# Changing the ring of weight panels, the form of the modulation panels and the order of the first blocks in a hybrid mLSTM and pooling layer

## The chip, the cores and the metric

The kernel is one program that runs on all 8 cores of a Trainium2 chip, each with its own rows of the output and without an exchange between cores. The metric is the device time of the slowest core in microseconds (us). A change of 2% or less counts as no change.

## The reference

One layer over 2048 latent tokens (a grid of 32 rows of 64) and 256 context tokens, 1024 channels, everything fp32. Cut to what matters here:

```python
mod = silu(c) @ ada_w + ada_b             # shift, scale, gate: 3 x 1024; the same with c_ctx for the context
h = rmsnorm(x, norm_w) * (1 + scale) + shift
q, k, v, o, z_m, gates, p, z_p, g = split(h @ in_w)
h_m = bi_mlstm(q, k, v, gates)            # 4 heads of 256, both directions, started from the context's state
y_m = (headnorm(h_m) * sigmoid(o) * silu(z_m)) @ branch_m_w
a = box_mean(p, w, both grid axes) - p    # windows w = 2, 4, 8, 16 for 4 groups of 128 channels
y_p = (einsum(a, pool_w) * pool_scale * silu(z_p)) @ branch_p_w
x = x + gate * ((sigmoid(g_m) * y_m + sigmoid(g_p) * y_p) @ out_w)
out = rmsnorm(x, final_norm_w)
```

## The kernel before

**Split products.** Each fp32 operand of the large products is split into a high half (an fp32r rounding, written by ScalarE) and a low half (the raw value minus the high half, written by VectorE or POOL). TensorE forms three products for each pair: high by high, low by high, high by low (`three`, L541 to L543).

**Panels and their ring.** All weights and token blocks come in panels of 1 MB (128 x 2048), in the order of the list `PANELS`, by SyncE's queue (`panel_in`). A panel of the ring has one of two raw places, two high places and two low places (48 KB a partition). `ahead(n)` on ScalarE writes the high halves of all panels up to n, on VectorE or POOL the low halves; ScalarE waits in `slot_free` until TensorE is done with the panel two before, and a raw place is loaded again once both halves of the panel in it are made. The first six panels have places of their own.

**The head.** Four "scale" panels (`ada` 4 to 7) are multiplied by silu(c) and silu(c_ctx): 4 columns of a high and a low half by L580 (8 matmuls of 128x256) and L582 (8 more) for each panel. Their rows are turned into columns (L589) and give `modA` = (1 + scale) * norm_w, by which ScalarE scales the high half of each token block (L944) and VectorE its low half (L1189). Then five blocks of 256 tokens go by, in `G_ORDER` = 5, 6, own, 0, 1: the core's own tokens and the neighbours that its pooling windows reach. Of each, gates are projected (`gates`), then the parts of p that the windows need, with `pst` as their place. The two `wp` panels are the weights of p. The four "shift" panels come after blocks 6 and own (`SHIFT_AFTER`). The squares of a block (L961, ScalarE) are folded three times on POOL (L1763, L1765), summed by TensorE with a column of ones (`norm_sums`), and VectorE forms the inverse root for 256 columns at a time (`rb`, L1273). POOL multiplies the parts by it (`scale_parts`). `scale_own` (L1209) multiplies the own block, loaded again as `xl` 0, by modA and rb; `hl` is its modulated form, split (ScalarE, then VectorE L1184).

**Projections.** `zp`, `q` (4 heads) and `k` (4 heads) of the own block follow. `mixed`, POOL's pooled result, is multiplied by pool_w (`mix`) ahead of the third head of k. k's result is the matrix qh/ql (q times the weights of k, so that all blocks can be scored from their raw channels).

**S stage.** For each of nine blocks (`S_ORDER`, context first), four tiles `s` of 128 x 512: 24 matmuls each. The first four blocks have gates, squares and norms too (`GATED`). Ahead of the first block stand the rows of q that come from the shift: `qbr` (L735), then `qbb` (4 tiles, L743), read by ScalarE (L1025, L1029). Behind blocks 0 and 1 come the `adag` panels (the gate third of ada_w), two each, with ScalarE's high halves `oh` and POOL's low halves `ol`.

**Then** gp, bp, o, z, the Y stage, v, gm, bm and out. The V stage's `lo` is POOL's. PSUM tiles go through five banks in the order of one list (`TILES`); each engine reads its tiles in that order. Two more banks, 5 and 7, take the norm sums in turn.

Of the kernel before, what the change touches and what calls it, by code (L numbers as in the profile page):

```python
# [24 lines left out]
P = 128  # L25
# [37 lines left out]
G_ORDER = [5, 6, B_OWN, 0, 1]  # L63
# [26 lines left out]
def f32(ap):  # L90
# [4 lines left out]
SHIFT_AFTER = {6: SHIFT[:2], B_OWN: SHIFT[2:]}  # L95
# [7 lines left out]
PANELS = ([("ada", n) for n in SCALE] + [("xg", 5)] + [("wp", n) for n in (1, 0)] + [("xg", 6)]  # L103
          + [("ada", n) for n in SHIFT[:2]] + [("xg", B_OWN)] + [("ada", n) for n in SHIFT[2:]] + [("xg", 0), ("xg", 1), ("xl", 0)]
# [13 lines left out]
def own_place(n):  # L118

    kind, i = PANELS[n]  # L120
    return kind in ("xl", "wp", "adag") or kind == "ada" and i in SHIFT


RING = [n for n in range(NP) if not own_place(n)]
SLOT = {n: i % 2 for i, n in enumerate(RING)}
LAST_IN_SLOT = dict(zip(RING[2:], RING))

# [12 lines left out]
def count_low_halves():  # L140

    no, made = [], {True: 0, False: 0}
    for n in range(NP):
        made[on_pool(n)] += 1
        no.append(made[on_pool(n)])
    return no


LO_NO = count_low_halves()
# [7 lines left out]
def s_tiles(b):  # L157

    return [(c, n) for n in range(2) for c in range(2)] if b == S_ORDER[-1] else [(c, n) for c in range(2) for n in range(2)]


def list_tiles():

    tiles = [(("ada", n), "a") for n in SCALE]
    for b in G_ORDER:
        tiles.append((("gate", b), "a"))
        tiles += [(("p", b, g), "v") for g in range(PG) if pool_part(b, g)]
        tiles += [(("ada", n), "a") for n in SHIFT_AFTER.get(b, [])]
# [7 lines left out]
    tiles += [(("qbr", n), "a") for n in range(2)] + [(("qbb", j, n), "a") for j in (1, 0) for n in range(2)]  # L176
    for b in S_ORDER:
        for c, n in s_tiles(b):
            tiles.append((("s", b, c, n), "v"))
            if c == n == 0 and b in GATED:  # L180
                tiles.append((("gate", b), "a"))
        tiles += [(("adag", n), "a") for n in ADAG_AFTER.get(S_ORDER.index(b), [])]
# [40 lines left out]
LAST_TILE = last_tiles()  # L223


def build_program():
# [43 lines left out]
    ring = [at(f"raw{n}", PLACES + 8 * KB * n, [P, PAN]) for n in range(2)]  # L270
    first = [at(f"first{n}", SREG + 8 * KB * n, [P, PAN]) for n in range(4)]
    raw = ring + first + [ring[n % 2] for n in range(6, NP)]
    hi = [at(f"hi{n}", PLACES + 8 * KB * (2 + n), [P, PAN], FP32R) for n in range(2)]
    lo = [at(f"lo{n}", PLACES + 8 * KB * (4 + n), [P, PAN], FP32R) for n in range(2)]
# [6 lines left out]
    sh = [[at(f"sh{r}{n}", SREG + 16 * KB * n + 8 * KB * r, [P, PAN], FP32R) for n in range(2)] for r in range(2)]  # L281
# [16 lines left out]
    ol = [at(f"ol{n}", a, [P, PAN], FP32R) for n, a in enumerate((SREG + 8 * KB, SREG + 24 * KB, SREG + 8 * KB, MISC))]  # L298
# [11 lines left out]
    qbr = late("qbr", 13 * KB, [4, 2, 512])  # L310
# [17 lines left out]
    wpl = at("wpl", QREG + 16 * KB, [P, 2, 2, KT, P], FP32R)  # L328
    pst = [at(f"pst{g}", QREG + 32 * KB + 4 * PWID * sum(PROWS[:g]), [P, PROWS[g], PWID]) for g in range(PG)]
# [59 lines left out]
    mt = at("mt", QREG + 61 * KB + 512, [P, KT, 4])  # L389
# [3 lines left out]
    c_in = sem("c_in"); cols_in = sem("cols_in"); ident_in = sem("ident_in"); late_in = sem("late_in"); raw_in = [sem(f"raw_in{n}") for n in range(4)]  # L393
    first_in = [sem(f"first_in{n}") for n in range(6)]
# [5 lines left out]
    squared = sem("squared"); sq_step = sem("sq_step"); sq_summed = sem("sq_summed"); r_summed = sem("r_summed")  # L400
    r_ms = sem("r_ms"); r_root = sem("r_root"); r_made = sem("r_made"); r_masked = sem("r_masked"); p_scaled = sem("p_scaled")
# [44 lines left out]
    def halves(n):  # L446
# [6 lines left out]
        if kind == "ada" and i in SHIFT:  # L453
            return sh[0][i % 2], sh[1][i % 2]
# [10 lines left out]
    with es, nc.Block() as block:  # L465

        @block.sync
        def _(sp):
            def panel_in(n):
                if n < 6:  # L470
                    sp.dma_start(raw[n][:, :], source(n)).then_inc(first_in[n], 16)
                    return
                for a in range(2):
                    m = n - 2 if n >= 8 else n - 6
                    whole = PANELS[m][0] in ("xg", "xs", "xl")
                    high_done(sp, m, 1 if whole else a)
                    low_done(sp, m, 1 if whole else a)
                    if has_squares(m):
                        sp.wait_ge(squared, SUM_NO[PANELS[m][1]] + 1)
                    sp.dma_start(part(raw[n], a), source(n)[:, a * HALF:(a + 1) * HALF]).then_inc(raw_in[2 * (n % 2) + a], 16)  # L480
# [4 lines left out]
            for n in range(1, 6):  # L485
                panel_in(n)
            for dst, s in ((ones[:, :], ones_d), (wg[:, :, :], wg_d.rearrange("p (a b) -> p a b", a=KT)),
                           (pick[:, :, :], pick_d.rearrange("p (a b) -> p a b", a=HEADS))):
                sp.dma_start(dst, s).then_inc(c_in, 16)
            for n in range(6, NP):  # L490
                panel_in(n)
                if n == 8:
# [1439 lines left out]
```

## Time and profile before

| | us |
|---|---|
| median of 3 runs | 971.86 |
| lowest and highest run | 967.53 and 987.78 |
| span of the profiled execution, slowest core | 955.5 |
| spans of all 8 cores in it | 945.1 to 955.5 |
| TensorE matmuls busy | 842.7 (88%) |
| VectorE busy | 603.1 (63%) |
| POOL busy | 335.3 (35%) |
| ScalarE busy | 299.1 (31%) |
| DMA queue of the panels | 28.9% of 16 engines |

PE is TensorE's matmuls, DVE VectorE, ACT ScalarE, SP SyncE. The span is what the hardware profiler saw between the first and the last instruction of the slowest core (core 1); the run's device time is a little longer. Bracketed in a row of a timeline or of groups is the idle time ahead of an instruction and what ended it. Instructions with one line and shape that follow each other are one row with their count.

### The profile page before, as it was taken

What the parts mean: (1) busy time and instruction counts of PE and PEld (TensorE: products, weight loads), DVE (VectorE), ACT (ScalarE), POOL (GpSimd) and SP (SyncE); (2) the same over time, 40 slices, a digit from 0 to 9 for tenths busy, and PEclk for the clock granted to TensorE, in tenths of its full rate; (3) what the DMA queues carried; (4) which work ended last, traced back from release to release, by engine and by line L of the source; (5) the groups of instructions that cost most, each with busy time, mean ns of one, the idle gap of its engine ahead of it and who ended that gap; (6) DMA issues with size and microseconds to landing.
All of it is one profiled execution on the core that took longest, in us unless ns stands there. A gap on an engine that the chain in (4) does not pass through costs nothing.

```text
span 955.5 us, 13737 instructions; the slowest of 8 cores (945.1 to 955.5 us)
## 1 busy us (share of the span) xinstructions
PE 842.7 (88%) x4774; PEld 719.8 (75%) x4774; DVE 603.1 (63%) x897; ACT 299.1 (31%) x433; POOL 335.3 (35%) x174
## 2 busy tenths in 40 slices
PE   3488879889999999999859899799988999896995
PEld 2387779766878888888757799678867888786985
DVE  4656757751142324787996857898898886655443
ACT  4644335455241201112422234021122112345331
POOL 1302649413521000002566523244534453344331
PEclk9679779999999979999879978899999999998998
DMA  8473244532321111011414422211103111233541
GB/s 269 132 222 100 78 127 131 159 114 89 94 84 45 45 45 45 3 53 56 139 60 133 133 88 89 88 46 44 45 1 133 44 46 45 85 94 132 176 133 45
DMA packets 24172, 88.08 MB, mean 92 GB/s; under 512 B 2852, under 2 KB 3496, under 8 KB 23208
## 3 DMA queue, kind: packets, MB, share of 16 engines
q1 hardware_dynamic: 24104, 87.20, 28.9%
q8 instruction: 40, 0.66, 0.3%
q14 instruction: 28, 0.23, 0.1%
HBM read 86.14 MB, written 1.05 MB: 91 GB/s over the span
## 4 chain that ended last, share of the span: by engine, by line
PE 67%; DVE 15%; issue 7%; ACT 6%; DMA 3%; POOL 2%; DVEq 0%; ACTq 0%; SPq 0%; POOLq 0%
PE bank L541 19%; PE bank L543 19%; PE bank L542 19%; DMA raw<-w_wp 2%; DVE lo L1189 1%; PE bank L830 1%; ACT hi L954 1%; POOL lo L1750 1%; DVE lo L1197 1%; ACT hi L944 1%; DVE acc L1452 1%; PE bank L580 1%; POOL plo L1853 1%; PE bank L582 1%; PE bank L754 1%
## 5 line engine op out<-in xcount | busy, mean ns | idle before, releaser
L1750 POOL TENSOR_TENSOR lo<-raw,hi 128x1024 fp32r<-128x1024 f32 x64 | 167.9, 2644 | 313.5 <-ACT hi L954 313.5
L541 PE MATMUL bank<-qh,hi 128*128 128x512 f32 (+1 forms) x512 | 184.9, 361 | 15.4 <-POOL lo L1750 15.4
L543 PE MATMUL bank<-qh,lo 128*128 128x512 f32 (+1 forms) x512 | 182.4, 356 | 0.0
L541 PE MATMUL bank<-phi,hi 128*128 128x512 f32 x288 | 115.0, 399 | 13.9 <-DVE lo L1197 6.2
L541 PEld LDWEIGHTS bank<-qh,hi 128*128 128x128 f32 x512 | 103.9, 203 | 30.6 <-issue 19.3
L954 ACT ACTIVATE hi<-raw 128x1024 fp32r<-128x1024 f32 x102 | 102.4, 1050 | 74.3 <-PE bank L543 58.1
L543 PE MATMUL bank<-phi,lo 128*128 128x512 f32 x288 | 113.9, 395 | 0.0
L542 PE MATMUL bank<-plo,hi 128*128 128x512 f32 x288 | 113.8, 395 | 0.0
L542 PE MATMUL bank<-ql,hi 128*128 128x512 f32 x288 | 113.6, 395 | 0.0
L543 PEld LDWEIGHTS bank<-qh,lo 128*128 128x128 f32 x512 | 103.2, 201 | 11.8
L1648 DVE SCALAR_TENSOR_TENSOR yacc<-bank,modA,yacc 128x512 f32<-128x512 f32 x128 | 93.8, 744 | 26.8 <-PE bank L543 24.9
L1853 POOL TENSOR_TENSOR plo<-sst,phi 128x2048 fp32r<-128x2048 f32 x9 | 41.4, 4600 | 104.1 <-ACT phi L1078 104.1
L541 PEld LDWEIGHTS bank<-phi,hi 128*128 128x128 f32 x288 | 55.1, 191 | 30.2 <-issue 19.1
L1189 DVE SCALAR_TENSOR_TENSOR lo<-raw,modA,hi 128x256 fp32r<-128x256 f32 x104 | 52.2, 571 | 36.0 <-ACT hi L944 36.0
L1197 DVE TENSOR_TENSOR lo<-raw,hi 128x1024 fp32r<-128x1024 f32 x38 | 64.1, 1725 | 15.0 <-ACT hi L954 15.0
L1467 DVE SCALAR_TENSOR_TENSOR sst<-bank,rtok,qb 128x512 f32<-128x512 f32 x32 | 23.5, 747 | 74.8 <-PE bank L543 74.7
L542 PE MATMUL bank<-qh,hi 128*128 128x256 f32 x224 | 68.6, 306 | 0.0
L1763 POOL TENSOR_TENSOR sq<-sq 128x1024 f32<-128x1024 f32 (+1 forms) x18 | 35.0, 1947 | 85.9 <-ACT sq L961 84.6
L543 PEld LDWEIGHTS bank<-phi,lo 128*128 128x128 f32 x288 | 55.1, 191 | 11.8
L542 PEld LDWEIGHTS bank<-ql,hi 128*128 128x128 f32 x288 | 55.2, 192 | 11.1
L542 PEld LDWEIGHTS bank<-plo,hi 128*128 128x128 f32 x288 | 55.2, 192 | 11.2
L944 ACT ACTIVATE hi<-raw,modA 128x256 fp32r<-128x256 f32 x104 | 43.1, 497 | 61.6 <-PE bank L543 37.7
(315 smaller groups left out, 1732.4 us busy)
## 6 DMA issues: line engine op xcount, KB each, us to landing
raw<-xT SPq DMA_DIRECT2D x32, 512.0 KB, 4.4
raw<-xS SPq DMA_DIRECT2D x18, 512.0 KB, 3.9
raw<-wada SPq DMA_DIRECT2D x16, 512.0 KB, 4.7
raw<-w_q SPq DMA_DIRECT2D x8, 512.0 KB, 4.7
raw<-w_k SPq DMA_DIRECT2D x8, 512.0 KB, 4.6
raw<-w_gp SPq DMA_DIRECT2D x8, 512.0 KB, 4.3
raw<-w_o SPq DMA_DIRECT2D x8, 512.0 KB, 4.2
raw<-w_z SPq DMA_DIRECT2D x8, 512.0 KB, 3.8
```

The source lines that it names most:

```text
L541: pe.matmul(out, wh, xh, start=start, stop=False)
L542: pe.matmul(out, wh, xl, start=False, stop=False)
L543: return pe.matmul(out, wl, xh, start=False, stop=stop)
L944: ops = [act.activation(cut(hi[SLOT[n]])[:, :, k, :], x[:, :, k, :], ACT.Identity, scale=modA[:, k, j:j + 1]) for k in range(KT)]
L954: ops.append(act.activation(part(halves(n)[0], a), part(raw[n], a), ACT.Copy))
L1189: ops = [dve.scalar_tensor_tensor(out=cut(lo[SLOT[n]])[:, :, k, :], in0=x[:, :, k, :], scalar=modA[:, k, j:j + 1], in1=f32(cut(hi[SLOT[n]] ...
L1197: ops.append(dve.tensor_tensor(l, part(raw[n], a), f32(h), ALU.subtract))
L1467: read(("s", b, c, n), dve.scalar_tensor_tensor(out=sst[:, 2 * b + c, t], in0=out[:, :], scalar=rtok[:, 2 * b + c:2 * b + c + 1], in1=(qbc ...
L1648: read(key, dve.scalar_tensor_tensor(out=yacc[s], in0=out[:, :], scalar=a, in1=yacc[s], op0=ALU.mult, op1=ALU.add))
L1750: pool.tensor_tensor(part(l, a), part(raw[m], a), f32(part(h, a)), ALU.subtract).then_inc(split_lo_p, 1)
L1763: pool.tensor_tensor(s5[:, :, 0:k, :], s5[:, :, 0:k, :], s5[:, :, k:2 * k, :], ALU.add).then_inc(sq_step, 1)
L1853: pool.tensor_tensor(plo[:, 2 * b:2 * b + 2, :], sst[:, 2 * b:2 * b + 2, :], f32(phi[:, i % 2]), ALU.subtract).then_inc(p_lo, 1)
```

## The change

- **Ring.** Three slots of 16 KB in the same 48 KB. A slot has a raw place and a high place; the low half is written over the raw panel. A raw place can only be loaded again when TensorE is done with the panel three before (by halves, with the semaphore `half_used`), and ScalarE no longer waits for a free slot. `ada`, `wp` and `adag` have places of their own (`adag` in the places of `ol`).
- **Modulation panels.** `ada` 0 to 7 are no longer split: 8 fp32 matmuls with 2 columns each (`modulate_rows`). `adag` stays split.
- **Order.** `G_ORDER` is own, 6, 0, 5, 1, all four shift panels after block 0.
- **Norms.** VectorE folds the squares of the five blocks of the head, POOL still those of the four gated ones. Inverse roots are formed for 2 columns (`rtok`), spread by two fp32 matmuls against the identity (`spread_norms`), masked, and multiplied in when `pst` is written. POOL waits with the last steps of its first pooling group until the last square sum is made.
- **Shift rows of q** move behind the third s tile of the first S block: s(0,0), s(1,0), `qbr`, `qbb` of 1, gates, s(0,1), s(1,1), gates to tokens, `qbb` of 0. There the tile's pair is (128 tokens, 512 columns).

```diff
-G_ORDER = [5, 6, B_OWN, 0, 1]
+G_ORDER = [B_OWN, 6, 0, 5, 1]
-SHIFT_AFTER = {6: SHIFT[:2], B_OWN: SHIFT[2:]}
+SHIFT_AFTER = 0
-SLOT = {n: i % 2 for i, n in enumerate(RING)}
-LAST_IN_SLOT = dict(zip(RING[2:], RING))
+SLOT = {n: i % NSLOT for i, n in enumerate(RING)}
+BEFORE_IN_SLOT = dict(zip(RING[NSLOT:], RING))
@@ SyncE, panel_in
+                if own_place(n):
+                    if kind == "ada" and i in SHIFT:
+                        sp.wait_ge(tile_done, TILE_NO["ada", SCALE[i]] + 1)
+                    elif kind == "adag":
+                        free = {0: ("q", HEADS - 1), 1: ("k", HEADS - 1, 3), 2: ("adag", 0)}
...
-                    high_done(sp, m, 1 if whole else a)
-                    low_done(sp, m, 1 if whole else a)
+                        elif a == 0 and m in HALF_NO:
+                            sp.wait_ge(half_used, HALF_NO[m])
+                        else:
+                            sp.wait_ge(tile_done, last_of_half(m, a) + 1)
@@ TensorE
+                for k in range(KT):
+                    mm = pe.matmul(two(out[0:2, 0:T]), scn[:, k, :], cut(raw(PAN_NO["ada", n]))[:, :, k, :], start=k == 0, stop=k == KT - 1)
-                if SUM_ORDER[i] in HALO:
-                    mm = pe.matmul(bk[:, 0:T], ones[:, :], sqs[i % 2][:, :], start=True, stop=True)
+                for c in range(2):
+                    mm = pe.matmul(bk[:, c * P:(c + 1) * P], rtok[:, 2 * b + c:2 * b + c + 1].broadcast_to([P, P]), ident[:, :], start=True, stop=True)
@@ TensorE, S stage
+                    if i == 0:
+                        if (c, n) == (1, 0):
+                            shift_rows_of_q()
+                            shift_rows_spread(1)
+                            gates(b, p, xh, xl)
+                        elif (c, n) == (1, 1):
+                            gates_to_tokens(SUM_NO[b])
+                            shift_rows_spread(0)
@@ ScalarE, S stage
+                if i == 0:
+                    for n in range(2):
+                        act.activation(qbr[:, n, :], tile_ready(act, ("qbr", n))[0:4, :], ACT.Copy).then_inc(tile_read["a"], 1)
+                    shift_rows_spread(1)
+                    gate_rows(b)
+                    shift_rows_spread(0)
                 ahead(PAN_NO["xs", S_ORDER[min(i + 1, NB - 1)]])
@@ VectorE, parts
+                    read(("p", b, g), dve.tensor_tensor(pst[g][:, at_:at_ + nr, 8:8 + GRID_W], grid(out[:, a * GRID_W - c0:(a + nr) * GRID_W - c0]),
+                                                        grid(r[:, a * GRID_W:(a + nr) * GRID_W]), ALU.mult))
@@ POOL, pooling
+                if g == 0:
+                    squares_summed(pool, len(G_ORDER) - 1)
```

Two places where the order of instructions moved. In a row, `hi_51` is a place (its number tells places apart), and in brackets are the semaphores waited for. The first place is ScalarE from the shift rows of q to the high half of the second S block. Before:

```order
L1025 ACTIVATE qbr<-bank 4x512 [waits tile_done] x2
L1029 ACTIVATE qbc<-bank 128x512 [waits tile_done] x2
L1029 ACTIVATE qb<-bank 128x512 [waits tile_done] x2
L994 ACTIVATE rtok<-rtok 128x2 [waits r_ms]
L954 ACTIVATE oh_73<-raw_44 128x1024 [waits raw_in2]
L954 ACTIVATE oh_73<-raw_44 128x1024 [waits raw_in2,raw_in3]
L954 ACTIVATE oh_74<-raw_43 128x1024 [waits raw_in0]
L954 ACTIVATE oh_74<-raw_43 128x1024 [waits raw_in0,raw_in1]
L944 ACTIVATE hi_49<-raw_44,modA 128x2x128 [waits raw_in2,raw_in3,tile_done]
L944 ACTIVATE hi_49<-raw_44,modA 128x2x128 x7
L961 ACTIVATE sq<-raw_44 128x2048 [waits sq_summed]
L986 ACTIVATE growt<-bank 32x256 [waits gates_turned,tile_done]
```

The same place now:

```order
L1055 ACTIVATE rtok<-rtok 128x2 [waits r_ms]
L1104 ACTIVATE qbr<-bank 4x512 [waits tile_done] x2
L1088 ACTIVATE qbc<-bank 128x512 [waits tile_done] x2
L1050 ACTIVATE growt<-bank 32x256 [waits gates_turned,tile_done]
L1088 ACTIVATE qb<-bank 128x512 [waits tile_done] x2
L1028 ACTIVATE oh_72<-adag_raw_80 128x1024 [waits tile_done,place_in27]
L1028 ACTIVATE oh_72<-adag_raw_80 128x1024 [waits place_in27]
L1028 ACTIVATE oh_73<-adag_raw_81 128x1024 [waits tile_done,place_in28]
L1028 ACTIVATE oh_73<-adag_raw_81 128x1024 [waits place_in28]
L1015 ACTIVATE sq<-raw_45 128x2048 [waits raw_in4,raw_in5,sq_summed_p]
L1021 ACTIVATE hi_51<-raw_45,modA 128x2x128 x8
```

The reads of `qb`, which wait for tiles at the end of the first S block, now stand ahead of `oh`, of the squares and of the high half of the second block. The squares now come before that high half.

The second place is VectorE at the end of the head, around the scaling of `xl` 0 (L1209 before, L1274 now). Before:

```order
L1209 SCALAR_TENSOR_TENSOR raw_44<-raw_44,modA,rb 128x2x128 x7
L1242 COPY mt<-bank 128x32 [waits row_turned]
L1244 TENSOR_TENSOR mt<-mt 128x8x2 [waits mod_made]
L1246 TENSOR_TENSOR mt<-mt,cols 128x8x2 [waits mod_made]
L1302 COPY modB<-mt 128x16 [waits mod_made]
L1303 CAST bcat<-mt 128x8x2
L1305 TENSOR_TENSOR bcat<-mt,bcat 128x8x2 [waits mod_made]
L1286 COPY pst_110<-bank 128x64 [waits tile_done]
L1286 COPY pst_111<-bank 128x3x64 [waits tile_done]
L1286 COPY pst_112<-bank 128x4x64 [waits tile_done]
L1286 COPY pst_112<-bank 128x3x64 [waits tile_done]
L1184 SCALAR_TENSOR_TENSOR hl_56<-raw_44,modB,hl_55 128x256 [waits mod_made,split_hi]
```

Now:

```order
L1321 TENSOR_TENSOR sq<-sq 128x2x512 [waits squared,r_summed]
L1321 TENSOR_TENSOR sq<-sq 128x2x256 [waits sq_step_v]
L1323 TENSOR_TENSOR sqs_106<-sq 128x256 [waits sq_step_v]
L1254 SCALAR_TENSOR_TENSOR lo_47<-raw_44,modA,hi_50 128x2x128 [waits split_hi]
L1254 SCALAR_TENSOR_TENSOR lo_47<-raw_44,modA,hi_50 128x2x128 x3
L1254 SCALAR_TENSOR_TENSOR lo_47<-raw_44,modA,hi_50 128x2x128 [waits split_hi]
L1254 SCALAR_TENSOR_TENSOR lo_47<-raw_44,modA,hi_50 128x2x128 x3
L1347 TENSOR_SCALAR rb_halo<-bank,cols 128x256 [waits r_spread]
L1329 TENSOR_SCALAR rtok<-bank 128x2 [waits r_masked,r_summed]
L1357 TENSOR_TENSOR pst_117<-bank,rb_halo 128x4x64 [waits tile_done]
L1335 RECIPROCAL rtok<-rtok 128x2 [waits r_root]
L1274 SCALAR_TENSOR_TENSOR raw_45<-raw_45,modA,rb 128x2x128 [waits raw_in4,raw_in5,r_masked]
```

`raw_44` before and `raw_45` now hold `xl` 0. The three folds of the last block and its low half (L1254) now stand right ahead of the scaling, and between them the inverse root, the mask and the first parts of the last block; the shift's `modB` and `bcat`, which stood behind the scaling, are now made before those folds.

## Rows read from the trace of the kernel before

**Rows 1.** The page, busy time of the engines and granted clock in 40 slices.

```profile
PE 842.7 (88%) x4774; PEld 719.8 (75%) x4774; DVE 603.1 (63%) x897; ACT 299.1 (31%) x433; POOL 335.3 (35%) x174
...
PEclk9679779999999979999879978899999999998998
```

**Rows 2.** Windows of core 1: stretch, length, busy time (instructions) by engine, clock, DMA.

```profile
0.00:133.66 133.66, 90.38 (x600) 76.97 (x601) 80.29 (x128) 60.14 (x101) 36.32 (x34) 0.81 0.49 149
133.66:175.68 42.02, 39.18 (x294) 38.52 (x295) 31.95 (x23) 19.54 (x23) 39.01 (x28) 0.92 0.51 160
175.68:205.40 29.72, 26.31 (x204) 25.93 (x204) 21.81 (x33) 18.56 (x30) 3.00 (x5) 0.94 0.41 137
205.40:247.92 42.52, 39.26 (x161) 25.90 (x162) 8.16 (x17) 16.11 (x26) 18.21 (x10) 0.92 0.32 99
247.92:252.01 4.09, 4.09 (x37) 3.05 (x36) 0.75 (x1) 0.48 (x2) 0.00 (x0) 1.00 0.01 4
252.01:955.50 703.49, 643.43 (x3482) 549.46 (x3481) 460.11 (x696) 184.22 (x254) 238.72 (x100) 0.94 0.24 75
```

**Rows 3.** Timeline of PE, 7 to 27: start, duration, line, operation, count, [idle before].

```profile
12.44 1.87 PE L580 MATMUL bank<-hi,sc 128*4 128x256 f32 x8 [12.44 <-DVE lo L1197]
...
20.04 1.09 PE L580 MATMUL bank<-hi,sc 128*4 128x256 f32 x8 [0.89 <-DVE lo L1197]
```

**Rows 4.** DMA issues: KB of each and median us from issue to landing.

```profile
raw<-xT SPq DMA_DIRECT2D x32, 512.0 KB, 4.4
...
first<-xT SPq DMA_DIRECT2D x1, 1024.0 KB, 17.4
```

**Rows 5.** Timeline of DVE, 22 to 54.

```profile
20.86 2.36 DVE L1197 TENSOR_TENSOR lo<-first,hi 128x1024 fp32r<-128x1024 f32 x2 [0.97 <-ACT hi L954]
28.50 0.23 DVE L1234 CAST wgs<-wg_s 128x128 fp32r<-128x128 f32 x1 [5.28 <-DMA pick<-pick]
...
29.96 0.17 DVE L1252 SCALAR_TENSOR_TENSOR modA<-mt,cols 128x16 f32<-128x16 f32 x1
32.10 3.27 DVE L1189 SCALAR_TENSOR_TENSOR lo<-first,modA,hi 128x256 fp32r<-128x256 f32 x8 [1.97 <-ACT hi L944]
```

**Rows 6.** Timeline of PE, 507 to 517.

```profile
509.15 3.62 PE L827 MATMUL bank<-acc,pick 128*4 128x256 f32 x16
```

**Rows 7.** Timeline of POOL, 30 to 50.

```profile
44.34 4.12 POOL L1763 TENSOR_TENSOR sq<-sq 128x1024 f32<-128x1024 f32 x2 [2.56 <-ACT sq L961]
48.59 0.73 POOL L1765 TENSOR_TENSOR sqs<-sq 128x256 f32<-128x256 f32 x1
```

**Rows 8.** Timeline of DVE, 100 to 117.

```profile
102.51 1.75 DVE L1273 RECIPROCAL rb<-rb 128x256 f32<-128x256 f32 x1 [0.71 <-ACT rtok L994]
...
104.20 9.35 DVE L1189 SCALAR_TENSOR_TENSOR lo<-raw,modA,hi 128x256 fp32r<-128x256 f32 x8
113.48 3.24 DVE L1209 SCALAR_TENSOR_TENSOR raw<-raw,modA,rb 128x256 f32<-128x256 f32 x8
```

**Rows 9.** Timeline of PE, two waits of the projections.

```profile
185.07 0.55 PE L541 MATMUL bank<-qt,hi 128*128 128x256 f32 x1 [3.40 <-DVE lo L1197]
...
208.66 3.57 PE L735 MATMUL bank<-qh,bcat 128*4 128x512 f32 x8 [3.26 <-DVE ql L1349]
```

**Rows 10.** Timeline of ACT, 205 to 253.

```profile
221.50 0.60 ACT L1029 ACTIVATE qb<-bank 128x512 f32<-128x512 f32 x1 [0.26 <-PE bank L743]
...
223.69 3.89 ACT L954 ACTIVATE oh<-raw 128x1024 fp32r<-128x1024 f32 x4
234.33 3.32 ACT L944 ACTIVATE hi<-raw,modA 128x256 fp32r<-128x256 f32 x8 [6.75 <-DMA raw<-xT]
237.55 1.91 ACT L961 ACTIVATE sq<-raw 128x2048 f32<-128x2048 f32 x1
```

**Rows 11.** Timeline of POOL, 220 to 250.

```profile
224.87 9.44 POOL L1750 TENSOR_TENSOR ol<-raw,oh 128x1024 fp32r<-128x1024 f32 x4 [14.69 <-ACT oh L954]
```

**Rows 12.** Timeline of ACT, 800 to 820.

```profile
813.63 2.01 ACT L954 ACTIVATE hi<-raw 128x1024 fp32r<-128x1024 f32 x2 [6.28 <-PE bank L543]
```

More of the change, by code:

```diff
@@ L118, in own_place, with is_split @@
 def own_place(n):
-    kind, i = PANELS[n]
-    return kind in ("xl", "wp", "adag") or kind == "ada" and i in SHIFT
+    return PANELS[n][0] in ("ada", "wp", "adag")
+NSLOT = 3
 RING = [n for n in range(NP) if not own_place(n)]
-SLOT = {n: i % 2 for i, n in enumerate(RING)}
-LAST_IN_SLOT = dict(zip(RING[2:], RING))
+SLOT = {n: i % NSLOT for i, n in enumerate(RING)}
+LOAD_NO = {n: i // NSLOT + 1 for i, n in enumerate(RING)}
+BEFORE_IN_SLOT = dict(zip(RING[NSLOT:], RING))
+HALVED = ("zp", "q", "gp", "o", "z", "v", "gm", "bm", "out")
+HALF_NO = {n: i + 1 for i, n in enumerate(n for n in range(NP) if PANELS[n][0] in HALVED)}
+def is_split(n):
+    return PANELS[n][0] != "ada"
 def has_squares(n):
@@ L179, in list_tiles @@
             tiles.append((("s", b, c, n), "v"))
-            if c == n == 0 and b in GATED:
+            if b == S_ORDER[0]:
+                if (c, n) == (1, 0):
+                    tiles += [(("qbr", j), "a") for j in range(2)] + [(("qbb", 1, j), "a") for j in range(2)] + [(("gate", b), "a")]
+                elif (c, n) == (1, 1):
+                    tiles += [(("qbb", 0, j), "a") for j in range(2)]
+            elif c == n == 0 and b in GATED:
                 tiles.append((("gate", b), "a"))
@@ L223, with last_of_half @@
 LAST_TILE = last_tiles()
+def last_of_half(n, a):
+    kind, b = PANELS[n]
+    if kind == "xs":
+        return max([TILE_NO["s", b, a, j] for j in range(2)] + ([TILE_NO["gate", b]] if b in GATED else []))
+    return TILE_NO["bp", b, a] if kind == "bp" else LAST_TILE[n]
 def build_program():
@@ L428, in build_program, with raw @@
     GATE_COL = 320
-    VECTORS_IN, TABLES_IN = 16 * 3, 16 * 5
+    VECTORS_IN, TABLES_IN = 16 * 4, 16 * 4
+    def raw(n):
+        kind, i = PANELS[n]
+        return {"ada": lambda: first[i % 4], "wp": lambda: wp_raw[i], "adag": lambda: adag_raw[i]}.get(kind, lambda: ring[SLOT[n]])()
     def high_done(e, n, a=1):
-        e.wait_ge(split_hi, 2 * n + a + 1)
+        e.wait_ge(split_hi, 2 * (HI_NO[n] - 1) + a + 1)
     def low_done(e, n, a=1):
@@ L669, in _ @@
[L669 to L679 removed]
+                if i:
+                    spread_norms(i)
+                parts_ = [g for g in range(PG) if pool_part(b, g)]
@@ L1251, in _ @@
-            modulation(len(SCALE), bank[5][:, 4 * KT:], 0, V_ADA + KT)
-            dve.scalar_tensor_tensor(out=modA[:, :, :], in0=mt[:, :, 0:2], scalar=1.0,
+            dve.wait_ge(row_turned, len(SCALE))
+            dve.tensor_tensor(mt[:, :, :], bank[5][:, 0:2 * KT].rearrange("p (f j) -> p f j", j=2),
+                              cols[:, V_ADA + KT:V_ADA + 2 * KT].unsqueeze(2).broadcast_to([P, KT, 2]), ALU.add).then_inc(mod_made, 1)
+            dve.wait_ge(mod_made, 1)
+            dve.scalar_tensor_tensor(out=modA[:, :, :], in0=mt[:, :, :], scalar=1.0,
@@ new lines, in mean_squares, with inverse_roots, norms @@
+            def mean_squares(i):
+                b = SUM_ORDER[i]
+                dve.wait_ge(r_summed, i + 1)
+                dve.tensor_scalar(rtok[:, 2 * b:2 * b + 2], bank[(5, 7)[i % 2]][:, T:T + 2], 1.0 / D, EPS, ALU.mult, ALU.add).then_inc(r_ms, 1)
+            def inverse_roots(i):
+                b = SUM_ORDER[i]
+                dve.wait_ge(r_root, i + 1)
+                dve.reciprocal(rtok[:, 2 * b:2 * b + 2], rtok[:, 2 * b:2 * b + 2]).then_inc(r_made, 1)
+            def norms(i):
+                mean_squares(i)
+                inverse_roots(i)
```

454 lines of the change are left out of this document (219 added, 235 removed).

## The prediction

> **What bounds the kernel now.** I read the page first: TensorE's matmuls are busy for 842.7 of the 955.5 us [rows 1], the granted clock is low in the first slices and 0.9 to full later, so what can be won is idle time of TensorE, most of it early. The windows then show where it lies [rows 2]. Up to the first product of zp at 133.66 TensorE is busy for 90.38 us, 43.3 idle, at a mean clock of 0.81. In zp and q it idles 2.8 of 42.02 us, in k 3.4 of 29.72, in the shift rows and the first S block 3.3 of 42.52. The short stretch behind that block (the first two `adag` tiles) has no gap at all: 4.09 of 4.09. From there to the end 60.1 of 703.49 us are idle, and there `ahead` keeps its place, so I take those waits over, all but one of the V stage. The last view is the timeline, read engine by engine, to see which wait ends last at each gap.
>
> All sums are against the profiled execution, 955.5 us. The median of the runs is 971.86, 16.4 above it; I add these 16.4 at the end.
>
> **The head, fp32 modulation panels.** TensorE waits 12.44 us for the first panel, its high half and its low half [rows 3]. Without the split I take away the part of low half (2.36 a panel, so 1.18 a half) and of high half that lies behind the landing, and put the first matmul at 9. A panel now costs 8 fp32 matmuls of 256 columns. The nearest row is a group with 4 stationary columns, 16 records for 8 matmuls, 3.62 us at full clock [rows 6]; the old pair costs 2 x 1.09 at full clock, 1.87 + 1.91 at the start [rows 3]. I take 3.62 for 2 columns too: 8 x (3.62 - 2.18) = +11.5. The bounds are 2.18 (no more than now) and 7.24 (half clock, as the first row of [rows 3] is slower than the second). In return VectorE loses eight pairs of low halves of 2.36 [rows 5] and ScalarE as many high halves, and `modA`, which now comes at 29.96 behind a wait of 5.28 for the last small table [rows 5], comes at about 27.3: SyncE now issues that table one panel earlier, and the turned rows of the fourth panel are what is left to wait for.
>
> **The head, norms.** The five inverse roots of 256 columns (0.42 + 1.75 each, [rows 8]) leave VectorE; TensorE loses the sums of 256 columns and gains two small fp32 products a block, about -2 in all. VectorE gains the folds: 1024, 512 and 256 columns. By 2.36 for two operations of 1024 columns [rows 5] that is about 2.2 (up to 2.6 with the waits between), against 4.12 + 0.73 on POOL [rows 7]. The cover is that VectorE has just lost more than it gains.
>
> **The head, summed.** TensorE's work: 90.38 + 11.5 - 2 = about 100. Its idle time: 9 at the start; 2.5 for `modA` and the first high half; 1.8 for the low halves of `wp`; 4.5 for the fold of the last block, because ScalarE's square (1.91, [rows 10]) stands behind the copy of the gates there, and the last block's norm sum waits for the fold; 8 for the end chain on VectorE. That chain is low half (3.27), scaling (3.24), `hl` (3.27), then half of zp's low half. Together 26, so zp would start at 126 against 133.66.
>
> But the end chain has company. POOL may finish its first pooling group once the last fold is made, and that fold now stands right ahead of this chain in VectorE's order. All of the pooling, 39.01 us in 28 instructions where it lies now beside zp and q [rows 2], then starts beside three groups of eight two-input instructions. What this does is in [rows 8]: eight such instructions take 9.35 us at 104.20 while POOL folds and scales, the same count 3.24 at 113.48 when it rests. So +6.1 a group, 18.3 for three, less 2.5 that my 8 us of end chain already hold: +15.8. The bounds are nothing and 24 x 1.39 = 33. zp then starts at 141.6, **+7.9**.
>
> The Trainium skill ("SBUF — State Buffer", section "Who interferes with whom") says that a VectorE instruction with two SBUF inputs and a GpSimd instruction that reads SBUF exclude each other, and that the loser blocks for the whole instruction. That speaks against this change more than the row does, as pooling instructions are longer than those beside 104.20; it is the rival "one for one" below, whose time is worked out there without it.
>
> **zp, q and k.** With POOL's pooling over before q ends, the low halves of VectorE run alone, and `mixed` is there when k wants it. The 2.8 idle of zp and q goes, with some clock: **-3.5**. The 3.40 in front of k's fourth product (VectorE's low half, behind the late `mixl` [rows 9]) goes: **-3.4**. If the pooling ended later than about 164, this gain would be gone.
>
> **First S block.** The 3.26 wait for `ql` ahead of `qbr` [rows 9] goes, as s(0,0) and s(1,0) give cover. In return the sum of squares of the context waits for POOL's folds (up to 4.85, [rows 7]) and a tile for its bank (2): **-1**, between -3.3 and +2.
>
> **Behind the first S block.** The order of ScalarE shows it: the reads of `qb` now stand ahead of `oh`, `sq` and the next high half. They wait for the last tiles of the block, so nothing for what follows can start before. Counting from the end of those tiles: `qb` 0.7, `oh` 3.89, square 1.91, half of the high half 1.7 [rows 10] make 8.2. POOL's four low halves `ol` take 9.44, 2.36 each [rows 11], from 1.8 on, then the folds 4.12 + 0.73. VectorE's low half of the next block starts at 8.2 and lies beside all this; it ends at 8.2 + 9.35 = 17.6 by [rows 8], 18.6 if it meets the longer `ol`. VectorE's evictions of s(0,1) and s(1,1) (0.75 each, [rows 2]) are queued behind that low half, and the second `adag` tile needs the bank of s(0,1). So that tile starts at about 19.3 and takes 2, and the next s tile starts at about 21.3 instead of 4.09: **+17**. The lower bound is 10 (only POOL's `ol` and folds, 1.8 + 9.44 + 4.85 less what the tiles cover), the upper 20 (with a colder clock after the gap). Before, the same work was hidden: ScalarE made `oh` at 223.69 and POOL `ol` at 224.87 [rows 10, 11], under the block's matmuls, which end at 247.92.
>
> **Ring.** The load of a panel is now issued when TensorE is done with the panel three before. It lands 4.4 us later [rows 4] (17.4 for a whole panel in the crowded start, where nothing is loaded a second time), and a panel carries 5.9 us of matmuls or more, two panels deep: no cost; uncovered, it would be 4.4 a panel. SyncE's queue puts two waits ahead of token panels (`adag` 1 behind k, `adag` 2 behind the tile of `adag` 0); the panels behind them are needed a block later, about 10 us of slack. A gain is one wait of ScalarE for a slot, 6.28 us at 813.63 [rows 12], of which TensorE feels a part: **-1.5** (0 to -4).
>
> **Sum.** +7.9 - 3.5 - 3.4 - 1 + 17 - 1.5 = +15.5. Span 971.0, time 987.4.
>
> **Rivals.**
> 1. *One for one* (ends slower). POOL always has an instruction waiting, so each of the 24 instructions of the end chain waits for one whole pooling instruction. Their mean is 39.01 / 28 = 1.39 [rows 2], which holds waits of its own; [rows 8] give 6.1 / 8 = 0.76. With 1.1 the price is 26 instead of 18.3: 995.1, 2.4% slower. For it: the slow group of [rows 8] is slow throughout. Against: some of the chain falls into pauses of VectorE, in which POOL gets on alone. It decides from about 0.93 us an instruction.
> 2. *One price is missing.* Either the pooling does not meet the end chain (it waits for its first mult until the last fold, and could come later): 987.4 - 15.8 = 971.6. Or the tail costs +3 instead of +17, if `ol` and folds were ready: 973.4. Against the second stands the order, which allows no earlier start.
> 3. *Both are missing*, and the head has no 9 us of idle time in its middle and end (zp at 117): -16.7 - 3.5 - 3.4 - 1 + 3 - 1.5 = -23.1, 948.8. For it: VectorE and ScalarE lose about 20 us of work each in the head.
> 4. *The clock does not rise under the fp32 panels.* Both levels occur: 1.2 GHz in the first row of [rows 3], 2.4 in the second. If the four shift panels run at the lower, they cost 4 x 3.62 more: 1001.9. Against: the group of [rows 6], fp32 with few columns, ran at the full clock behind full work.
>
> **Chances.** The sum as forecast 0.38 (own range 978 to 996), one for one 0.20, one price missing 0.22, both missing 0.12, clock 0.08. About 2% either way (952.4 to 991.3) is what a measurement of this kernel can tell from no change. Slower by more than that: most of the first rival, all of the fourth and a quarter of the forecast, 0.33. Faster: most of the third, 0.10. Within: 0.57. The range 955 to 1001 leaves out most of the third and the upper half of the fourth, with a little of the first, about 0.17.
>
> **What would show it.** `modA` at about 27; in the three eight-instruction groups of the end chain 9 us or more where POOL pools, 3.3 where it rests; zp's first product at about 142 (126 if the pooling misses the chain, 117 if the third rival holds); no wait for `mixl` in k; a gap of TensorE of 14 to 18 us between the `qb` tiles and the second block, ended by VectorE or POOL; the fp32 group of a panel at 3.6 us; ScalarE without its wait ahead of the high half of v 1. The forecast is wrong if the later stages, which I leave as they are, change: the ring would then have cost or brought something that no row here shows.

## The result and the profile after

| | before | after |
|---|---|---|
| undisturbed runs, first chip | 967.53 to 971.86 us | 979.58 and 980.55 us |
| median of all six runs | 970.94 | 1007.27 |
| ratio of the undisturbed runs, first chip | | 1.0107 (1.0074 to 1.0140) |
| ratio on a second chip | | 1.0195 (1.0170 to 1.0219) |
| span of the profiled execution | 955.5 | 977.7 |

Four of the six runs of the changed kernel fell on a die with a lower clock, which is why the median of all lies so far above the other two; everything below goes by undisturbed runs. The change makes the kernel slower by 1 to 2%: on the first chip that is less than the 2% that counts as a change, on the second the interval reaches beyond it. The forecast was 987.4 us, +15.5 us on the profiled execution.

The page of the changed kernel:

```profile
span 977.7 us, 13397 instructions; the slowest of 8 cores (959.2 to 977.7 us)
PE 863.9 (88%) x4784; PEld 729.7 (75%) x4784; DVE 576.5 (59%) x883; ACT 277.4 (28%) x410; POOL 287.6 (29%) x146
```

VectorE, ScalarE and POOL have less work, 26.6, 21.7 and 47.7 us less, as meant. TensorE shows 21 us more, against 842.7 in [rows 1]. The windows of core 1, cut at the same places in the program as [rows 2], tell the stages apart (length; busy TensorE, weight loads, VectorE, ScalarE, POOL; clock; DMA):

```profile
0.00:137.10 137.10, 96.56 (x617) 73.09 (x617) 68.10 (x119) 45.08 (x84) 32.99 (x36) 0.85 0.47 147
137.10:174.37 37.27, 37.27 (x288) 37.27 (x289) 19.05 (x18) 13.75 (x16) 0.43 (x1) 0.92 0.63 178
174.37:199.79 25.42, 24.87 (x206) 24.49 (x204) 19.90 (x27) 19.03 (x30) 2.86 (x2) 1.00 0.47 154
199.79:245.50 45.71, 39.50 (x161) 26.24 (x160) 7.98 (x15) 6.74 (x12) 1.54 (x2) 0.93 0.14 46
245.50:268.10 22.60, 7.65 (x37) 4.61 (x37) 10.85 (x10) 10.12 (x16) 13.96 (x7) 0.58 0.43 127
268.10:977.70 709.60, 658.00 (x3481) 563.99 (x3481) 450.64 (x696) 182.68 (x253) 235.82 (x100) 0.90 0.24 74
```

| stretch | before | after | difference | forecast |
|---|---|---|---|---|
| head | 133.66 | 137.10 | +3.4 | +7.9 |
| zp, q | 42.02 | 37.27 | -4.8 | -3.5 |
| k | 29.72 | 25.42 | -4.3 | -3.4 |
| first S block | 42.52 | 45.71 | +3.2 | -1 |
| tail of it | 4.09 | 22.60 | +18.5 | +17 |
| the rest | 703.49 | 709.60 | +6.1 | -1.5 |

The +6.1 of the last line is one of the clock, not of the ring: core 1 has 0.90 there instead of 0.94, and 658.00 us of busy TensorE where core 3 of the same execution has 636.02. Core 3 has nearly the same clock before and after in that stretch, 0.94 and 0.95, and less busy time. Its window in the trace of before, then (whole lines, core 3) in that of after:

```profile
252.01:955.50 703.49, 642.15 (x3478) 548.21 (x3476) 459.70 (x695) 183.55 (x252) 238.61 (x100) 0.94 0.23 75
```

```profile
268.10:977.70 709.60, 636.02 (x3477) 544.29 (x3476) 453.57 (x694) 181.53 (x252) 238.25 (x100) 0.95 0.24 72
```

From the second block's first s tile to its last matmul core 3 takes 693.3 us before (251.1 to 944.4) and 683.5 after (266.4 to 949.9): 9.8 less. It is no exception: the eight cores take 688.7 to 693.5 before, and 682.1 to 687.1 in the changed kernel on the second chip.

Core 1 makes the head look cheaper than it is on most cores. The first product of zp starts at 126.8 to 133.7 before, core 1 the last of the eight, and at 134.7 to 137.4 after: by the medians, 128.7 and 136.5, it comes 7.8 us later. The second block's first s tile comes 19.8 us later (247.7 and 267.5).

What fills the head's end is in VectorE's timeline of the changed kernel:

```profile
104.17 7.00 DVE L1254 SCALAR_TENSOR_TENSOR lo<-raw,modA,hi 128x256 fp32r<-128x256 f32 x8
...
112.54 8.36 DVE L1274 SCALAR_TENSOR_TENSOR raw<-raw,modA,rb 128x256 f32<-128x256 f32 x8
...
122.86 12.42 DVE L1249 SCALAR_TENSOR_TENSOR hl<-raw,modB,hl 128x256 fp32r<-128x256 f32 x8 [1.03 <-ACT hl L1006]
```

These three groups answer to [rows 8]. Together they take 27.8 us; at 3.24 to 3.27 they would take 9.8. The price of the pooling beside them is 18.0 us, where the forecast put 18.3: 3.8, 5.1 and 9.2 for the three groups, not 6.1 for each. On TensorE the first product of zp waits for this chain, and the tail of the first S block shows its two waits:

```profile
137.10 0.55 PE L582 MATMUL bank<-hl,hi 128*128 128x256 f32 x1 [11.53 <-DVE lo L1262]
...
252.10 1.87 PE L621 MATMUL bank<-oh,sc 128*4 128x256 f32 x8 [6.60 <-POOL ol L1830]
...
264.02 1.87 PE L621 MATMUL bank<-oh,sc 128*4 128x256 f32 x8 [8.35 <-DVE sst L1545]
```

The two adag tiles that stood behind each other without a gap now stand 12 us apart. The fp32 panels, from the same timeline, answer to [rows 6]:

```profile
88.33 3.62 PE L638 MATMUL bank<-first,scn 128*2 128x256 f32 x16
```

Two stationary columns cost what four cost, 3.62 us at full clock. The first two panels took 8.9 us (9.64 to 18.57): up to 13.4 us their matmul records stand 0.43 us apart instead of 0.22, the lower of the two levels of the clock.

### The profile page after: what moved, and what is told of

Read it like the earlier page. It is cut to its first block, busy times and chain, and to the rows that moved or that the text cites. A ratio compares the mean times of both kernels' runs of the same rounds, so it can differ in the third digit from the quotient of the medians.

```text
span 977.7 us, 13397 instructions; the slowest of 8 cores (959.2 to 977.7 us)
## 1 busy us (share of the span) xinstructions
PE 863.9 (88%) x4784; PEld 729.7 (75%) x4784; DVE 576.5 (59%) x883; ACT 277.4 (28%) x410; POOL 287.6 (29%) x146
## 4 chain that ended last, share of the span: by engine, by line
PE 73%; DVE 13%; issue 5%; ACT 5%; DMA 1%; POOL 1%; DVEq 0%; ACTq 0%; SPq 0%; POOLq 0%
PE bank L582 21%; PE bank L583 20%; PE bank L584 20%; PE bank L638 3%; DVE lo L1254 2%; PE bank L897 2%; ACT hi L1028 1%; DVE raw L1274 1%; DVE acc L1529 1%; PE bank L810 1%; PE bank L678 1%; POOL lo L1830 1%; DVE lo L1262 1%; DMA ident<-ident 1%; DVE hl L1249 1%
## 5 line engine op out<-in xcount | busy, mean ns | idle before, releaser
L1830 POOL TENSOR_TENSOR lo<-raw,hi 128x1024 fp32r<-128x1024 f32 x64 | 164.6, 2594 | 315.5 <-ACT hi L1028 315.5
L582 PE MATMUL bank<-phi,hi 128*128 128x512 f32 x288 | 118.0, 410 | 11.1 <-DVE lo L1262 5.6
L583 PE MATMUL bank<-plo,hi 128*128 128x512 f32 x288 | 117.6, 408 | 0.0
L584 PE MATMUL bank<-phi,lo 128*128 128x512 f32 x288 | 117.4, 408 | 0.0
L584 PEld LDWEIGHTS bank<-qh,lo 128*128 128x128 f32 x512 | 106.5, 208 | 11.8
L1028 ACT ACTIVATE hi<-raw 128x1024 fp32r<-128x1024 f32 x98 | 98.0, 1048 | 24.5 <-DMA raw<-w_gp 10.3
L1254 DVE SCALAR_TENSOR_TENSOR lo<-raw,modA,hi 128x256 fp32r<-128x256 f32 x112 | 66.6, 667 | 43.2 <-ACT hi L1021 43.2
L582 PE MATMUL bank<-hl,hi 128*128 128x256 f32 x160 | 48.8, 305 | 17.3 <-DVE lo L1262 11.5
L1143 ACT ACTIVATE phi<-sst 128x2048 fp32r<-128x2048 f32 x9 | 17.2, 1915 | 138.7 <-DVE sst L1708 97.7
L1262 DVE TENSOR_TENSOR lo<-raw,hi 128x1024 fp32r<-128x1024 f32 x34 | 48.9, 1481 | 9.3 <-ACT hi L1028 9.3
## 6 DMA issues: line engine op xcount, KB each, us to landing
first<-wada SPq DMA_DIRECT2D x8, 1024.0 KB, 18.6
```

What stands on the lines that cost most here:

```text
L582: pe.matmul(out, wh, xh, start=start, stop=False)
L583: pe.matmul(out, wh, xl, start=False, stop=False)
L584: return pe.matmul(out, wl, xh, start=False, stop=stop)
L1028: ops.append(act.activation(part(halves(n)[0], a), part(raw(n), a), ACT.Copy))
L1254: ops = [dve.scalar_tensor_tensor(out=cut(lo[SLOT[n]])[:, :, k, :], in0=x[:, :, k, :], scalar=modA[:, k, j:j + 1], in1=f32(cut(hi[SLOT[n]] ...
L1262: ops.append(dve.tensor_tensor(l, part(raw(n), a), f32(h), ALU.subtract))
```

## The experiments

Each kernel is the changed one with the edit shown, unless it says otherwise, and each ratio is to the kernel before on the same chip. Landmarks are read from the traces of cores 0, 1, 3 and 7; a range is that over the four. The kernels ran on three further chips, on which the kernel before takes 954.6 to 955.8 us at the median; a difference to the changed kernel is one to its run below, in part on another chip.

**The changed kernel on a second chip.**

> The changed kernel as it is, beside the kernel before on the chip that runs the three below. All theories: ratio to before about 1.011, zp at 135 to 137, second block's first s tile at 266 to 268.

Ratio 1.0195 (1.0170 to 1.0219), not the expected 1.011: the intervals of the two chips do not meet, and why is open. zp starts at 136.0 to 137.0, the second block's tile at 267.3 to 269.7. All eight cores end within 959.8 and 965.3 us, at clocks of 0.919 to 0.923. The landmarks repeat the first trace; the comparisons below use this run.

**High halves ahead of the last reads of qb.**

```diff
                     gate_rows(b)
+                    ahead(PAN_NO["xs", S_ORDER[1]])
                     shift_rows_spread(0)
```

> The changed kernel, with one line more in ScalarE's first S block: the high halves of adag 0 and 1, the square and the high half of the second block are made before the last two reads of qb instead of behind them. Theory (the tail is a queue on ScalarE): the stretch from the last qbb tile to the second block's first s tile, 22.60 us in the changed kernel, shrinks to 4 to 6 us, so the span falls by 15 to 18 us; zp still starts at 137. Rival (POOL's ol and folds are the price wherever they stand, since POOL is slow): the stretch shrinks by less than 8 us. Rival (the change is paid elsewhere and the gap only shows it): the gap goes and the time stays within 5 us.

Ratio 1.0055 (1.0035 to 1.0074). The s tile of the second block starts at 251.1 to 254.6 instead of 267.3 to 269.7, with zp at the same place: 14 to 17 us. The stretch behind the `qbb` tiles is 7.4 to 8.3 us instead of 22.1 to 22.6, a little more than the 4 to 6 expected, and the median falls by 13.5 us, not 15 to 18; both rivals fall. ScalarE of this kernel (core 4):

```profile
232.88 3.89 ACT L1028 ACTIVATE oh<-adag_raw 128x1024 fp32r<-128x1024 f32 x4
236.68 1.90 ACT L1015 ACTIVATE sq<-raw 128x2048 f32<-128x2048 f32 x1
238.48 3.29 ACT L1021 ACTIVATE hi<-raw,modA 128x256 fp32r<-128x256 f32 x8
245.90 0.60 ACT L1088 ACTIVATE qb<-bank 128x512 f32<-128x512 f32 x1 [4.13 <-PE bank L799]
```

The same work is done 13 us earlier, under the block's matmuls. So the tail is a queue on ScalarE, and POOL's `ol` costs nothing where it has cover. About 14 of the tail's 18.5 us go away by one line; the gap left is 2.0 us, for VectorE's reading behind its low half.

**The second adag tile and its bank.**

```diff
-                    if (i, c, n) == (0, 1, 0):
+                    if (i, c, n) == (0, 1, 1):
                         ahead(PAN_NO["xs", S_ORDER[1]])
```

> The changed kernel, with VectorE's low half of the second S block put behind its readings of s(0,1) and s(1,1) instead of ahead of them. Theory (the second adag tile waits for the bank of s(0,1), and so for that low half): this tile, which starts at 264.0 with 8.35 us idle before it, starts at about 257 when POOL's last ol is made; the second block's first s tile then waits only for the low half itself (about 264) and starts 3 to 4 us earlier than 268. Rival (the bank is not what it waits for): its start stays within 1 us.

Ratio 1.0155 (1.0091 to 1.0219), too wide to tell from the changed kernel's 1.0195. The landmark is sharper: the second block's tile starts at 263.4 to 265.9, 3 to 4 us earlier. TensorE of core 2:

```profile
257.83 1.07 PE L621 MATMUL bank<-oh,sc 128*4 128x256 f32 x8 [1.25 <-POOL ol L1830]
...
264.57 0.98 PE L693 MATMUL bank<-ones,sqs 128*128 128x1 f32 x4 [4.76 <-DVE lo L1254]
```

The second adag tile starts with POOL's last `ol`, at 256.0 to 258.9 instead of 263.2 to 266.1, and the wait moves on to the low half itself, as the theory had it.

**POOL's pooling held back.**

```diff
             pool.wait_ge(late_in, TABLES_IN)
+            low_done(pool, PAN_NO["xl", 0])
             for g in range(PG):
                 pool_group(g)
```

> The changed kernel, with POOL's whole pooling held until VectorE has made the low halves of xl 0. Theory (one POOL instruction for each two-input instruction of VectorE): the three groups of eight at the end of the head fall from 7.00, 8.36 and 12.42 us to about 3.3 each, 18 us less, and zp starts at 119 to 121 instead of 137.10; pooling then lies beside zp and q, whose low halves slow down, and ends at about 160, before mix wants it. Span 12 to 17 us less. Rival (the end chain is long by its own dependences, the slow groups are waits for ScalarE): zp starts later than 130.

Ratio 1.0107 (1.0055 to 1.0159). zp starts at 119.1 to 121.0, 16 to 17 us earlier. VectorE of core 0:

```profile
104.02 3.25 DVE L1254 SCALAR_TENSOR_TENSOR lo<-raw,modA,hi 128x256 fp32r<-128x256 f32 x8
...
110.66 3.23 DVE L1274 SCALAR_TENSOR_TENSOR raw<-raw,modA,rb 128x256 f32<-128x256 f32 x8
...
116.35 3.25 DVE L1249 SCALAR_TENSOR_TENSOR hl<-raw,modB,hl 128x256 fp32r<-128x256 f32 x8
```

The same 24 instructions, on the same data, with POOL at rest: 9.7 us instead of 27.8. That shows the cause. But zp to the first s tile now takes 75 us instead of 68, since pooling runs beside zp and q and ends at 164.5: nearly half of the gain is given back there. The second block's tile comes 9 to 10 us earlier, and the median falls by 6.5 us, where 12 to 17 were expected.

**Both edits.**

> Both edits of the two kernels above. Theory: their gains add, since they lie in different stretches: 27 to 34 us less than the changed kernel, thus 17 to 24 us less than the kernel before, ratio to before 0.975 to 0.983. Rival (what the head gains is given back at k or the first S block, by a wait for mixed): less than 20 us below the changed kernel.

Ratio 0.9958 (0.9915 to 1.0000); by medians 22 us less than the changed kernel, where 27 to 34 were expected and less than 20 would have spoken for the rival. That is in between: the gains lie in different stretches, but the theory left out what comes back in zp and k.

**The pooling moved to where VectorE rests.** `mixed` shared its place with the squares, and so POOL's first group had to wait for the last fold. With a place of its own:

```diff
-    mixed = at("mixed", SREG + 32 * KB, [P, PG, T])
+    mixed = at("mixed", MISC, [P, PG, T])
@@ POOL
-                if g == 0:
-                    squares_summed(pool, len(G_ORDER) - 1)
...
+                if g == PG - 1:
+                    low_done(pool, PAN_NO["xl", 0])
```

and with the earlier high halves.

> The changed kernel with the earlier high halves on ScalarE (as in the first kernel of the first set) and with mixed in a place of its own, 4 KB that nothing else uses at that time: POOL then needs no wait for the last square sum, pools its first three groups between 63 and 100 us, where VectorE rests under the four fp32 shift panels, and only its last group is held until the low halves of xl 0 are made. Theory (the gain of moving the pooling was half given back in k, where mixed came 6 to 8 us late): zp at 119 to 121 as with the whole pooling held, and the first s tile at 186 to 189 instead of 195, so 6 to 9 us less than the kernel with both edits. Rival (k is held up by something else, such as the loads of the ring): the first s tile stays at 194 or later.

Ratio 0.9856 (0.9819 to 0.9892): 1.4% below the kernel before, less than what counts as a change but clear of noise, and 31 us below the changed one. zp starts at 119.0 to 121.5, the first s tile at 186.4 to 189.0, where it was 195.1 to 197.0 with both edits. POOL's third group (its first and last instruction) ran here:

```profile
86.43 1.87 POOL L1852 TENSOR_TENSOR pta<-pst 128x800 f32<-128x800 f32 x1
...
94.51 0.72 POOL L1878 TENSOR_TENSOR mixed<-mixed,pst 128x256 f32<-128x256 f32 x1
```

under the shift panels, in a time in which VectorE has nothing to do.

**The context block's halves earlier.** To this kernel:

```diff
                 for n in range(4):
+                    if (h, n) == (HEADS - 2, 2):
+                        ahead(PAN_NO["xs", S_ORDER[0]])
```

> The kernel above, and ScalarE makes the square and the high half of the context block ahead of the last two reads of k's third head instead of behind them. Theory (the first S block, which lost the cover of the shift rows, waits for this block's low half): TensorE's idle time ahead of the first norm sum of the S stage, 4.41 us in the changed kernel, falls to 0 to 2, about 3 us less than the kernel above. Rival (it waits for the reads of k instead): the wait moves to k and the time stays within 1 us.

Ratio 0.9822 (0.9795 to 0.9849); the interval overlaps that of the kernel above, and the medians, 3 us apart, settle nothing. By the trace the rival held in the main: on core 1 TensorE waits 3.23 us in k for `ql` and 1.18 at the norm sum, 4.4 in all, as much as the single wait of 4.36 there without the edit. On cores 0, 3 and 7 the two waits add up to 3.4 to 3.6 us, so about 1 us is gained.

```profile
185.17 0.55 PE L582 MATMUL bank<-qt,hi 128*128 128x256 f32 x1 [3.23 <-DVE ql L1429]
...
189.25 0.99 PE L693 MATMUL bank<-ones,sqs 128*128 128x1 f32 x4 [1.18 <-DVE lo L1257]
```

**The folds back on POOL.** Both `square_sums` of the five blocks and the semaphores that they raise move from VectorE to POOL, ahead of the pooling.

> One part undone alone: the changed kernel with the squares of the five head blocks folded on POOL again, all else as changed. Theory: a fold takes POOL 4.85 us instead of VectorE's 2.5 and runs against VectorE's low halves, and TensorE's norm sum waits for the last two: zp 2 to 6 us later than in the changed kernel. Rival (VectorE is the engine of the head's end chain, so taking the folds off it helps): zp earlier by 1 to 3 us.

Ratio 1.0231 (1.0200 to 1.0263), beside 1.0195 for the changed kernel on the same chip. zp starts at 140.5 to 142.7, 4 to 6 us later: folding on VectorE is a gain. TensorE's wait for the last fold is 7.00 us instead of 4.90.

**Half of the shift panels.** This kernel leaves out half of the channels of the shift.

```diff
-                for k in range(KT):
+                kn = KT // 2 if n in SHIFT else KT
+                for k in range(kn):
```

> The changed kernel with the four shift panels multiplied over half of the channels only (4 fp32 matmuls a panel instead of 8, so the shift is left half computed). Theory (the fp32 panels lie in the open on TensorE, 0.45 us a matmul): zp starts 16 x 0.45 = 7.2 us earlier, at 129 to 130, and the span falls by as much. Rival (VectorE's chain sets the end of the head whatever TensorE does): zp starts less than 3 us earlier.

Ratio 1.0107 (1.0071 to 1.0143); zp at 128.6 to 130.6, 6 to 8 us earlier. A shift panel costs 1.89 us for 4 matmuls, and all of it lies in the open. The median is 5.9 us below that of the changed kernel.

```profile
84.69 1.89 PE L639 MATMUL bank<-first,scn 128*2 128x256 f32 x8
```

**Two slots.**

```diff
-NSLOT = 3
+NSLOT = 2
```

> The changed kernel with two ring slots instead of three (32 of 48 KB used). It prices the three-slot ring, which the prediction put at -1.5 us for the V stage and at nothing elsewhere. Theory (with the low half in place, a third slot is what hides loading and splitting): every panel of the ring then waits for landing 4.4 us, high half and low half behind the last product of the panel two before, while one panel of matmuls covers 5.9 us: 2 to 3 us for each of some 60 panels, 100 to 200 us slower. Rival (the loads have slack): less than 30 us slower.

Ratio 1.0714 (1.0690 to 1.0738), between theory and rival: 50 us more than the changed kernel, so the third slot carries much, but a panel loses less than a microsecond on average, not 2 to 3. The head grows by 8 to 11 us, the part from the first Y product to the end by 24 to 29.

**The longest wait left.** To the kernel with `mixed` in its own place:

```diff
                     row_factors()
+                    ahead(PAN_NO["gp", 3])
                     own_weights(2)
```

> The kernel with mixed in its own place and the earlier high halves, and in addition ScalarE makes the high halves of gp 3 ahead of the exponentials of own weights 2 and 3. It aims at the longest wait left, 12.3 us ahead of gp's last tile, which the change did not touch: POOL's low half comes late because ScalarE's high half stands behind a wait for VectorE. Theory: the wait falls to 4 to 7 us, span 5 to 8 us less than without. Rival (POOL and VectorE exclude each other there too, so the wait stays with POOL): less than 3 us.

Ratio 0.9922 (0.9891 to 0.9952): higher than without it (0.9856, on another chip; the intervals just touch). The wait ahead of gp's last tile fell to 3.4 to 4.6 us, and a new one stands behind it (core 1):

```profile
481.94 0.55 PE L582 MATMUL bank<-qh,hi 128*128 128x256 f32 x1 [4.50 <-POOL lo L1832]
...
502.54 3.01 PE L903 MATMUL bank<-lw,pick 128*4 128x256 f32 x6 [13.23 <-DVE lw L1588]
```

From the second block to the first Y product it takes 357 us instead of 346 on three of the four cores. The theory did not foresee this; the rival had the mechanism, in another place. `lw` follows on VectorE behind the groups that add up `acc` and `yacc` from two inputs. With gp's high halves earlier, POOL's `lo` starts at 463.09 instead of 470.48 on core 3 and runs beside them. The `yacc` group of core 3 without the edit, then with it:

```profile
470.26 3.25 DVE L1530 SCALAR_TENSOR_TENSOR yacc<-sst,alpha,yacc 128x256 f32<-128x256 f32 x8
```

```profile
474.78 10.18 DVE L1531 SCALAR_TENSOR_TENSOR yacc<-sst,alpha,yacc 128x256 f32<-128x256 f32 x8
```

The sixteen instructions of `acc` ahead of it take 17.97 us instead of 13.79. Together that is 11 us more, the size of the loss from the second block to the first Y product: the contention of the head once more. What the exponentials of `wown`, which were put back, and POOL's masks behind them add is not shown.

## Why the prediction was right, and where it was not

**Right in time and in the two prices that decide, in part by luck.** The slower case came by the mechanisms named. That the sum fits is luck in part. With core 3's last stretch the terms of the table add up to +6.2, and with the median core's 7.8 for the head to +10.6, where +15.5 was forecast and the ratios give 10 to 18. The forecast credited the later stages with 8.3 us too little and zp, q and k with 2.2 too little, and charged the first S block with 4.2 too little; these misses partly cancel. `modA` came at 27.4 (forecast 27.3). The contention with pooling cost 18.0 us (18.3), though 6.1 a group was right for none of the three (3.8, 5.1 and 9.2), so this agreement is partly luck too. The tail cost 18.5 (17), by the chain that was worked out: low half done at 263.0, 17.5 behind the last tile (18.6), second adag tile at 18.5 (19.3), next s tile at 22.6 (21.3). The earlier high halves show ScalarE's order as its cause, the reordered readings the bank as its second link. In zp, q and k the gains were 1.3 and 0.9 larger than said.

**The head.** Forecast 141.6, measured 137.1. With the contention taken out it was 123.3 by the sum (125.8 less the 2.5 us of contention in it), and the held pooling measured 119 to 121. Most of the difference is busy time, not idle time: TensorE is busy for 96.56 us where about 100 were forecast, and idle for 40.5 (41.6). The fp32 panels took 30.5 us against 21.0 for the old pairs, +9.5 instead of +11.5. The rivals without contention fall by the trace, and so does the one on the clock: the four shift panels took 14.6 us in all (81.12 to 95.71), at 3.62 each. The +7.9 itself was worked out against core 1, which gave +3.4; that the median over the cores gives 7.8 was not foreseen.

**The first S block was the step that failed**: -1 forecast, +3.2 measured. I let s(0,0) and s(1,0) cover the wait for `ql`, and did not ask what covers s(0,0) itself. Before, 16.4 us of shift rows stood there (205.40 to 221.80), and behind them the context's square, high half, low half and fold were long done. Now TensorE needs them at once and waits 4.41 us, ended by a low half that takes 5.4 us beside POOL's fold. The earlier context block shows that this wait moves into k for the most part, and that about 1 us of it can be won so on some cores.

**The later stages** were mis-sized: -1.5 forecast, -9.8 measured on core 3. The prediction had named a change of these stages as a sign of being wrong, and in this step it was. Between the second block's first s tile and the last matmul TensorE idles 45.8 us instead of 50.3 on core 3: the waits of 3.80 and 2.98 us (the second is the row below) are gone, and a new one of 1.59 stands at 879.18. Its busy time there fell from 643.1 to 637.7, with a clock of 0.951 instead of 0.946.

```profile
832.26 1.87 PE L558 MATMUL bank<-hi,bcat 128*4 128x256 f32 x8 [2.98 <-POOL lo L1750]
```

From the wait for `plo` late in the Y stage to the one for `sqh` in v it took 141.1 us (722.76 to 863.88) and now takes 135.0 (734.23 to 869.27), 6.1 of the 9.8. I had looked only at the wait for a slot in the V stage. Which part of the ring brings it is open: two slots instead of three cost 50 us, but that is no return to the old ring, and that was not tried.

**The baseline.** I added 16.4 us to the profiled span to reach the median. In the runs measured since, the slowest core's span and the run's time differ by about 2 us (977.7 and 979.58). By that, the profiled execution of before was some 10 us shorter than the runs listed with it (on the second chip they take 955 us at the median), and so the traces' difference of 22.2 us overstates the change, which is 10 to 18 us by the ratios. The term of 16.4 is thus one of the baseline, not of the change; it is in both sides of the forecast, 987.4 against 971.86, or 1.016, between the two measured ratios.

**One for one.** The rival put 26 us on the same chain, and its mechanism is the right one: in the held-back kernel POOL at rest gives 3.25 a group, 0.4 an instruction, and beside pooling each instruction of VectorE ends 0.3 us behind one of POOL's. The first three of POOL's beside the third group:

```profile
121.98 3.24 POOL L1851 TENSOR_TENSOR pta<-pst 128x1440 f32<-128x1440 f32 x1 [1.35 <-DVE pst L1357]
125.36 2.89 POOL L1851 TENSOR_TENSOR ptb<-pta 128x1280 f32<-128x1280 f32 x1
128.40 2.20 POOL L1851 TENSOR_TENSOR pta<-ptb 128x960 f32<-128x960 f32 x1
```

They end at 125.22, 128.25 and 130.60, and the first three of VectorE's group at 125.50, 128.54 and 130.89. The rival's price was too high, because 1.39 as mean of a pooling instruction held waits. In the trace with VectorE at rest the short ones take 0.7, and only the last group, beside instructions of 3.24, 2.89 and 2.20 us, comes near that mean: 12.42 - 3.25 = 9.2, 1.15 each. The Trainium skill ("SBUF — State Buffer", section "Who interferes with whom") describes this lock, held for a whole instruction; the trace agrees, with the numbers just given.

## What to carry to other kernels

When work moves to an earlier place, list what starts beside it: here a pooling that was off the path was freed to run beside the one chain of two-input VectorE instructions on which the next stage waits, and the chain then took as long as POOL's instructions beside it (27.8 us, POOL busy for 24.3 of them) instead of 9.8. When a read of a late tile is put ahead of `ahead(...)` on an in-order engine, everything that the call prepares is late by that tile; one line gave 14 us back here. And when a stage loses the work that stood in front of it, ask what that work had covered.

## What I had not expected of the hardware

How evenly the two engines take turns: eight instructions of VectorE beside eight of POOL in the third group, so that its 12.42 us follow POOL's durations one by one. The forecast had assumed, and the trace shows, that an fp32 group of 8 matmuls of 256 columns costs 3.62 us with 2 stationary columns as with 4.
